# Second model of a two-model forward pass: four banks for the query turns, block-diagonal compressed keys, up products by feature, and splits moved ahead of other work

**Profile.** How to read it: one execution, slowest core, us unless ns; L and a number is a source line. 1 busy time by engine, 2 the same in 40 slices (tenths; PEclk the granted TensorE clock), 3 DMA queues, 4 the chain that set the end, 5 groups by cost and what they waited for, 6 DMA issues and landing times.

```text
span 1726.6 us, 29988 instructions
## 1 busy us (share of the span) xinstructions
PE 1667.6 (97%) x12916; PEld 1533.8 (89%) x12916; DVE 1137.8 (66%) x1615; ACT 893.8 (52%) x1172; POOL 345.9 (20%) x395
## 2 busy tenths in 40 slices
PE   8999999999999997999999999999999999999998
PEld 7989999888999986789998888999977898899998
DVE  5557689756776679577666566767676766654455
ACT  6555545545556664455545555555544645444444
POOL 1212799401460006200000013010005300000000
PEclk9999999999999999999999999999999999999999
DMA  7445547565445553445554534755535622455551
GB/s 251 139 145 160 195 160 244 168 197 171 160 159 171 175 199 123 139 151 195 176 192 144 172 122 103 241 174 193 186 131 174 193 81 93 148 195 194 182 184 50
DMA packets 203396, 286.21 MB, mean 166 GB/s; under 512 B 6432, under 2 KB 162272, under 8 KB 203264
## 3 DMA queue, kind: packets, MB, share of 16 engines
q1 hardware_dynamic: 197584, 272.25, 47.8%
q0 software_dynamic: 2224, 5.75, 1.4%
q10 hardware_dynamic: 3456, 6.29, 1.1%
HBM read 279.03 MB, written 5.24 MB: 165 GB/s over the span
## 4 chain that ended last, share of the span: by engine, by line
PE 85%; DVE 9%; ACT 3%; issue 2%; POOL 1%; DMA 0%; ACTq 0%; SPq 0%; POOLq 0%; DVEq 0%
PE ps L107 84%; DVE wlo L119 3%; DVE arena L119 2%; ACT arena L113 1%; ACT whi L113 1%; PE ps L110 1%; DVE arena L137 1%; DVE xres L119 1%; POOL sm L119 1%; DVE arena L125 1%; DVE arena L131 0%; DVE sm L122 0%; DVE arena L122 0%; DVE arena L128 0%; DVE ol L119 0%
## 5 line engine op out<-in xcount | busy, mean ns | idle before, releaser
L119 DVE TENSOR_TENSOR wlo<-raw,whi 128x2048 fp32r<-128x2048 f32 (+2 forms) x259 | 603.5, 2337 | 271.9 <-ACT whi L113 271.7
L107 PE MATMUL ps<-xh,whi 128*128 128x256 f32 x2296 | 656.0, 286 | 3.8 <-DVE wlo L119 2.4
L107 PE MATMUL ps<-xl,whi 128*128 128x256 f32 x2296 | 651.4, 284 | 0.0
L107 PE MATMUL ps<-xh,wlo 128*128 128x256 f32 x2296 | 651.4, 284 | 0.0
L113 ACT ACTIVATE whi<-raw 128x2048 fp32r<-128x2048 f32 (+2 forms) x259 | 491.4, 1901 | 238.7 <-PE ps L107 235.2
L107 PEld LDWEIGHTS ps<-xh,whi 128*128 128x128 f32 x2296 | 441.7, 192 | 11.1 <-issue 5.0
L107 PEld LDWEIGHTS ps<-xl,whi 128*128 128x128 f32 x2296 | 441.9, 192 | 2.0 <-issue 0.2
L107 PEld LDWEIGHTS ps<-xh,wlo 128*128 128x128 f32 x2296 | 441.5, 192 | 0.1
L107 PE MATMUL ps<-whi,oh 128*128 128x512 f32 (+1 forms) x640 | 249.2, 389 | 0.7 <-ACT arena L113 0.7
L107 PE MATMUL ps<-wlo,oh 128*128 128x512 f32 (+1 forms) x640 | 247.2, 386 | 0.0
L107 PE MATMUL ps<-whi,ol 128*128 128x512 f32 (+1 forms) x640 | 246.6, 385 | 0.0
(11 more groups left out here) (150 smaller groups left out, 1690.5 us busy)
## 6 DMA issues: line engine op xcount, KB each, us to landing
raw<-in_ffn_w_up SPq DMA_DIRECT2D x88, 1024.0 KB, 5.1
raw<-in_ffn_w_down SPq DMA_DIRECT2D x44, 1024.0 KB, 4.9
raw<-in_sb_w_qkv SPq DMA_DIRECT2D x23, 1024.0 KB, 5.7
raw<-in_w_ffn_in SPq DMA_DIRECT2D x22, 1024.0 KB, 5.1
raw<-in_w_in SPq DMA_DIRECT2D x19, 1024.0 KB, 5.3
raw<-in_w_ffn_out SPq DMA_DIRECT2D x11, 1024.0 KB, 4.9
raw<-in_sb_w_o SPq DMA_DIRECT2D x8, 1024.0 KB, 4.9
raw<-in_sg_w_in SPq DMA_DIRECT2D x8, 1024.0 KB, 5.3
```

Of the source, the lines that this page charges most:

```text
L107: return NOP if self.e is None else self.e.matmul(*a, **k)
L119: return NOP if self.e is None else self.e.tensor_tensor(*a, **k)
```

**Timings so far.**

- median of 3 runs: 1727.94 us (1724.41 to 1728.23)
- profiled execution: its time, its span: 1728.38 us, 1726.6 us
- TensorE matmul busy: 1667.6 us, 97%
- TensorE weight load busy: 1533.8 us, 89%
- VectorE busy: 1137.8 us, 66%
- ScalarE busy: 893.8 us, 52%
- GpSimd busy: 345.9 us, 20%
- chain that ended last, by engine: TensorE 85%, VectorE 9%, ScalarE 3%, issue 2%, GpSimd 1%

**Task.**

```python
# x = first_block(...) ends with rmsnorm(x, final_norm_g); then, T = 256 tokens, 1024 features:
proj = rms_norm(x, g_mix) @ w_in
q_n, kc_n, vc_n, ks_n, vs_n, kw_n, vw_n, gate_n, q_m, k_m, v_m, gate_a, gate_b = split(proj)
# NSA: 8 heads in 2 groups of 4, head size 64; 15 compressed keys for each group
q = partial_rope(rms_norm(heads(q_n), q_gain))
kc = partial_rope(rms_norm(silu((blocks(kc_n) + pe_k) @ ck_w1) @ ck_w2, kc_gain))
vc = silu((blocks(vc_n) + pe_v) @ cv_w1) @ cv_w2
s_c = einsum('bgrtd,bgcd->bgrtc', q, kc) * ATTN_SCALE
p_c = masked_softmax(s_c, cmp_end <= t)
o_c = einsum('bgrtc,bgcd->bgrtd', p_c, vc)
y_nsa = g0 * o_c + g1 * o_selected + g2 * o_window
# MoBA: 8 heads, causal softmax attention over q_m, k_m, v_m
merged = sigmoid(gate_a) * (y_nsa @ w_up_nsa) + sigmoid(gate_b) * (y_moba @ w_up_moba)
x = x + merged @ w_out
```

**Patch.** Query turns: pairs 5 and 6 get PSUM banks 6 and 7 of their own instead of reusing 4 and 5, and are turned ahead of the `mix` projection. The compressed keys are stored block-diagonally by group, so that one matmul over all 128 rows gives the scores of both groups; 8 matmuls of 32 columns take the place of 16 of 16 columns over 64 rows, and a wait between the two groups goes. `merge_pe` loops over features outside and the two column blocks inside. Several high and low splits of weights change their place in the programs of ScalarE and VectorE: those of the value block ahead of the flattening of the compressed keys, those of the output projection ahead of the merge's own splits, and a call for a split ahead of the final norm's scaling.

```diff
@@ -1807,7 +1807,7 @@
         v = {"CM": carve(a2, 5632, 3, P), "CM2": carve(a2, 6016, 2, 16), "GG": carve(a2, 6048, 6, 64), "ROT": carve(a2, 6432, 2, 2, 8),
              "ROTC": carve(a2, 6464, 2, 8), "REP": carve(a2, 6480, 8, 16), "BDM": carve(a2, 6608, 8), "DUP": carve(a2, 6624, 2, P),
              "PE_T": carve(a2, 6880, 2, 16), "W2": carve(a2, 6912, 2, 2, 64), "PST": carve(a2, 7168, 2, P), "BD": carve(a2, 7424, 8, 64),
-             "KC": carve(a2, 7936, 2, 64), "VC": carve(a2, 8064, 2, 64), "KCT": carve(a2, 8192, 16), "HID": carve(a2, 8208, 2, 2, 30),
+             "KC": carve(a2, 7936, 2, 64), "VC": carve(a2, 8064, 2, 64), "KCT": carve(a2, 5376, 32), "HID": carve(a2, 8208, 2, 2, 30),
              "SCR": carve(a2, 8336, 256), "PS": carve(a2, 8600, 2, 256), "FG": carve(self.ar, 6144, D), "FG2": carve(self.ar, 7168, D)}
         for name, n in (("iv", 8), ("an", 24), ("sn", 24), ("cs", 24), ("rt", 24), ("pf", 3)):
             v[name] = self.small(name, n)
@@ -1962,6 +1962,9 @@
         self.turned_dve(dv, "second", 104)
         dv.wait_ge(*self.on("fn_rstd"))
         dv.tensor_scalar(rs[:, 2:4], rs[:, 2:4], 32.0, None, ALU.mult).then_inc(*self.up("fn", 2))
+
+    def x_norm_dve(self, dv):
+        v, rs = self.nsa_views(), self.small("rsf", 4)
         dv.wait_ge(*self.on("fn", 2))
         dv.wait_ge(*self.on("x_turned", "second", 7))
         for t in range(2):
@@ -1976,7 +1979,7 @@
     SQ_USE = {(name, t): 2 * i + t for i, name in enumerate(("qm", "km", "qn", "kvn")) for t in range(2)}
     SQ_KEY = [(name, t) for name in ("qm", "km", "qn", "kvn") for t in range(2)]
     BLOCK_BANKS = {"qm": (2, 3), "km": (0, 1), "vm": (6, 7), "qn": (2, 3), "kvn": (0, 1)}
-    QT_OUT = {3: ("qt_dve", 4), 4: ("qt_act", 5), 5: ("qt_dve", 4), 6: ("qt_act", 5), 0: ("qt_dve", 7), 1: ("qt_act", 7), 2: ("qt_dve", 7)}
+    QT_OUT = {3: ("qt_dve", 4), 4: ("qt_act", 5), 5: ("qt_dve", 6), 6: ("qt_act", 7), 0: ("qt_dve", 7), 1: ("qt_act", 7), 2: ("qt_dve", 7)}
     UNITS = ([(6 + h // 2, 10 + h // 2, h % 2, 8 + h, 4 + h, None) for h in range(8)]
              + [(r, 4, g, 4 * g + r, g, 1) for r in range(4) for g in range(2)]
              + [(r, 5, g, 4 * g + r, 2 + g, 2) for r in range(4) for g in range(2)])
@@ -2029,13 +2032,13 @@
         pe.wait_ge(*self.on("fl_cut"))
         self.heads_turn_pe(pe, V, 3, ("rope_moba",))
         self.heads_turn_pe(pe, V, 4, ("rope_moba",))
+        self.heads_turn_pe(pe, V, 5, ("vv_m", 0))
+        self.heads_turn_pe(pe, V, 6, ("vv_m", 1))
         w = self.tile(pe, "mix")
         pe.wait_ge(*self.on("head_out", "qn", 1))
         for k in range(KT):
             ins = self.mm3(pe, B[2][0:24, 0:256], w[0][:, k, :], w[1][:, k, :], self.xh[:, k, :], self.xl[:, k, :], k == 0, k == KT - 1)
         ins.then_inc(*self.up("tile", "mix"))
-        self.heads_turn_pe(pe, V, 5, ("qt_dve", 3))
-        self.heads_turn_pe(pe, V, 6, ("qt_act", 4))
         self.attend_pe(pe, N, V)
         for i in (1, 3):
             w = self.tile(pe, "mup", i)
@@ -2065,12 +2068,14 @@
 
     def merge_pe(self, pe, w, i, s):
         b = self.B[self.MERGE_BANK[i, s]]
-        for m in range(2):
-            c = slice((2 * s + m) * P, (2 * s + m + 1) * P)
-            for n, k in enumerate((0, 1, 2, 3) if i % 2 == 0 else (0, 2, 1, 3)):
-                pe.wait_ge(*self.on("ol", "y", 2 + k // 2 if i % 2 == 0 else k % 2))
-                kk = 4 + k if i % 2 == 0 else k
-                ins = self.mm3(pe, b[:, m * 256:(m + 1) * 256], w[0][:, k, c], w[1][:, k, c], self.oh[:, kk, :], self.ol[:, kk, :], n == 0, n == 3)
+        for n, k in enumerate((0, 1, 2, 3) if i % 2 == 0 else (0, 2, 1, 3)):
+            pe.wait_ge(*self.on("ol", "y", 2 + k // 2 if i % 2 == 0 else k % 2))
+            kk = 4 + k if i % 2 == 0 else k
+            for m in range(2):
+                o, c = b[:, m * 256:(m + 1) * 256], slice((2 * s + m) * P, (2 * s + m + 1) * P)
+                pe.matmul(o, w[0][:, k, c], self.oh[:, kk, :], start=n == m == 0, stop=False, skip_group_check=True)
+                pe.matmul(o, w[0][:, k, c], self.ol[:, kk, :], start=False, stop=False, skip_group_check=True)
+                ins = pe.matmul(o, w[1][:, k, c], self.oh[:, kk, :], start=False, stop=n == 3, skip_group_check=True)
         ins.then_inc(*(self.up("tile", "mup", i) if s else self.up("mup_half", i)))
 
     def y_turn_pe(self, pe, V, p):
@@ -2163,16 +2168,12 @@
             pe.wait_ge(*self.on("bd"))
             pe.wait_ge(*self.on("qt_dve", 0))
             pe.wait_ge(*self.on("qt_act", 1))
-            for g in range(2):
-                r_ = slice(64 * g, 64 * g + 64)
-                for t in range(2):
-                    for r in range(4):
-                        o = ((2 * t + g) * 4 + r) * 16
-                        ins = pe.matmul(side[:, o:o + 16], QT[r_, r, t * P:(t + 1) * P], N["KCT"][r_, :],
-                                        start=(g == t == r == 0), stop=True, skip_group_check=True)
-                ins.then_inc(*self.up("c_scores", g))
-                if g == 0:
-                    pe.wait_ge(*self.on("c_scores", 0))
+            for t in range(2):
+                o = side[:, t * P:(t + 1) * P].rearrange("p (g r c) -> p g r c", g=2, r=4)
+                for r in range(4):
+                    ins = pe.matmul(o[:, :, r, :], QT[:, r, t * P:(t + 1) * P], N["KCT"].rearrange("p (g c) -> p g c", g=2),
+                                    start=(t == r == 0), stop=True, skip_group_check=True)
+            ins.then_inc(*self.up("c_scores"))
 
         def c_turned():
             pe.wait_ge(*self.on("c_prob"))
@@ -2187,7 +2188,7 @@
 
         def compress(c, i):
             w = self.tile(pe, "cmp", c, i)
-            pe.wait_ge(*self.on("vv_m", 1))
+            pe.wait_ge(*self.on("qt_act", 6))
             for l in range(8):
                 o = (c * 16 + 8 * i + l) * 30
                 ins = self.mm3(pe, side[0:30, 256 * c:256 * c + 256], V["fh"][:, o:o + 30], V["fl"][:, o:o + 30], w[0][:, l, :], w[1][:, l, :],
@@ -2197,7 +2198,7 @@
         def gate(i, m):
             if m == 0:
                 self.w_gate = self.tile(pe, "gz", i)
-                pe.wait_ge(*(self.on("gz_out", i - 1) if i else self.on("vv_m", 0)))
+                pe.wait_ge(*(self.on("gz_out", i - 1) if i else self.on("qt_dve", 5)))
             ins = self.feat_major(pe, self.w_gate, m, 8, B[6][:, m * 256:(m + 1) * 256], self.xh, self.xl)
             if m == 1:
                 ins.then_inc(*self.up("tile", "gz", i))
@@ -2295,9 +2296,9 @@
         cuts("qm")
         ac.wait_ge(*self.on("x_norm"))
         squares("qm", 12, 8)
+        cuts("km")
         ac.wait_ge(*self.on("fl_in"))
         ac.activation(V["fh"][:, 0:960], self.ar2[:, 4608:5568], ACT_F.Copy).then_inc(*self.up("fh_cut"))
-        cuts("km")
         squares("km", 20, 8)
         cuts("vm")
         ac.wait_ge(*self.on("tile", "vm", 1))
@@ -2307,19 +2308,18 @@
         squares("qn", 0, 8)
         cuts("kvn")
         self.heads_turn_act(ac, V, 4)
+        self.heads_turn_act(ac, V, 6)
         squares("kvn", 8, 4)
         self.cut_hi(ac, ("mix",))
         ac.wait_ge(*self.on("tile", "mix"))
         ac.activation(V["GTF"], B[2][0:24, 0:256], ACT_F.Sigmoid).then_inc(*self.up("mix_sig"))
-        self.heads_turn_act(ac, V, 6)
         self.attend_act(ac, N, V)
         for i in (1, 3):
-            self.cut_hi(ac, ("mup", i))
-            for s in range(2):
-                s2 = i - 1 + s
+            self.cut_hi(ac, ("mup", 3) if i == 1 else ("proj", "second", 0))
+            for s2 in (i - 1, i):
                 ac.wait_ge(*self.on("gate_sum", s2))
                 ac.activation(self.xh[:, 2 * s2:2 * s2 + 2, :], V["GZ"][0][s2], ACT_F.Copy).then_inc(*self.up("oh", "second", s2))
-        for i in range(4):
+        for i in range(1, 4):
             self.cut_hi(ac, ("proj", "second", i))
 
     def heads_turn_act(self, ac, V, p):
@@ -2382,6 +2382,7 @@
                 gate_sig(1, 2 * n - 48)
                 gate_sig(1, 2 * n - 47)
         self.y_turn_act(ac, 1)
+        self.cut_hi(ac, ("mup", 1))
         for s in range(4):
             gate_sig(0, s)
 
@@ -2457,12 +2458,15 @@
             dv.wait_ge(*self.on("head_ss", *last))
             dv.tensor_scalar(rv, rv, 1.0 / 64, EPS, ALU.mult, ALU.add).then_inc(*self.up("turn_mean", h0))
 
+        self.cut_lo(dv, ("kc",), 0)
+        self.x_norm_dve(dv)
         self.cut_lo(dv, ("kc",))
         cuts("qm")
         dv.wait_ge(*self.on("gg_in5"))
         dv.wait_ge(*self.on("x_norm"))
         for t in range(2):
             heads("qm", 12, 8, t, 3)
+        self.cut_lo(dv, ("km", 0))
         KT2, PE_T = V["KT2"], N["PE_T"]
         for c in range(2):
             bv = B[4 + c][:, :].rearrange("p (g t) -> p g t", g=2)
@@ -2476,9 +2480,9 @@
                     bias = PE_T[:, c, 8 * hf:8 * hf + 8].unsqueeze(2).to_broadcast([P, 8, 15])
```

(22 more changed lines are left out.)

**Predicted.** The prediction took TensorE to bound the second model's mixer, busy all but a few short holes. Its terms, 1.0 + 3.3 + 0.7 + 1.2 + 4.0 = 10.2 us, gave 1717.7 us, range 1712.5 to 1723.0.

**Effect.** Run time stayed within half a per cent, down by 0.42%.

The changed kernel takes 1719.40 us (median of 5 runs, 1717.96 to 1720.51) against 1727.18 us before (median of 5 runs, 1724.41 to 1728.23): ratio 0.9958, 95% interval 0.9945 to 0.9970, so 7.8 us less where 10.2 were forecast.

The account below looks back on a forecast made before the run.

Parts of the forecast that it names:

- the compressed scores: In the 6.18 us row with the scores: fewer records save 2.6 us, the clock behind about 1.7 more; counted 4.0 us.
- the early turns: Ahead of the first scores: closing the 2.53 us hole saves about 2.4, the clock up to 1.7; 3.3 us counted.
- its other side: Attention loop: late VectorE or ScalarE opens TensorE holes with slow clock; three would give 1730.4 us; slower had chance 0.04.
- The value block's split ahead of the flattening: Ahead of the value block: the split comes before the flattening of compressed keys, closing the 1.01 us hole; 1.0 us saved.
- Merges by feature and the earlier output split: In the tail: up products by feature save 0.70 us and the earlier output split 1.20 us.
- the split "ahead of the final norm's scaling": Mixer's first hole, 1.63 us: should stay, because the split asked for was already made by the last feed-forward layer.

**Why the prediction was nearly right, and which terms were wrong.**

The forecast was 1717.7 us, 10.2 below before; measured were 1719.4, 7.8 below in time and 7.0 by the trace. The direction and the mechanism held (TensorE is the bound, and the gain is its holes, its records and its clock), but two terms were off in opposite directions: the compressed scores gave 1.35 us more than forecast, and the early turns lost 2.06 us where 3.3 were to be saved. Part of the closeness of the total is that luck.

**The main cause of the gain: the compressed scores.** Eight matmuls of 32 columns in place of sixteen of 16 shorten the stretch with the scores from 11.01 to 5.66 us, 5.35 us where 4.0 were forecast; this part alone in the kernel before gave the same 5.35 us and a ratio of 0.9967. The rest of the stretch, gate matmuls, fell from 4.83 to 3.12 us, the 1.7 us that the forecast named as possible. The row itself fell from 6.18 to 2.54 us, 3.64 where 2.6 were counted: the forecast left the remaining 22 records at the row's old mean of 0.163 us each, in which the slow clock was already, and they took 0.115. By the granted clock before, 0.73 on average over the row and 0.63 over the rest of the stretch, about 3.5 of the 5.35 us are the clock's; this is an estimate from these figures. Sixteen matmuls over full rows, without the wait between the groups, brought back 38 records, the clock of 0.50 and the time of before (ratio 0.9995). So the gain comes from running eight wider matmuls instead of sixteen narrow ones, more through the clock than through work saved; number and width were not tried apart.

**The step that failed: the four banks.** The forecast was that turning pairs 5 and 6 early, in banks of their own, saves 3.3 us, by closing the hole ahead of the first scores and by the clock behind it. The hole did close (2.53 to 0.44 us) and the clock behind it stayed up, but the banks cost 2.06 us net: with the turns put back into the old banks, the mixer took 214.06 us instead of 216.12. Against that kernel, and from the first query block on, TensorE came 3.6 us sooner to the turn of pair 0 (after 80.5 us instead of 84.1). That turn waits for ScalarE's SiLU, which came 1.6 us sooner (82.8 instead of 84.4), and for GpSimd's scaling and rotation of the heads, which came 5.8 us later (83.7 instead of 77.9). It stood idle 3.38 us there and then ran at the clock of 0.50: 2.60 us more up to the compressed scores. The prediction had named this as its other side (late engines in the loop, holes with a slow clock behind) but looked at ScalarE and VectorE. It did not weigh GpSimd, whose chain in the kernel before ended 3.8 us ahead of that turn (1354.68 against 1358.47), and which is busy for all 3.60 us of the window behind the hole on which the forecast rests. Running 24 gate matmuls ahead of that turn closed the hole to 0.50 us, kept the clock at 1.00 and brought the kernel to 1712.97 us, ratio 0.9929: 5.44 us less up to the last part of the mixer. That shows that the idle stretch and its clock ate the gain. GpSimd is not alone in it: with its two powers left out the hole was still 1.57 us, ended by ScalarE.

**GpSimd became slower too.** Its ten instructions took 22.1 us in the changed kernel and 17.2 with the turns put back, and they began 0.9 us later, counted from the first query block. The traces show why: VectorE's splits lie elsewhere beside them. Two of the ten raise to a power, and the second of these took 2.27 us in the kernel before and 3.41 after, where a split of VectorE was running as it began:

```profile
1338.79 2.27 POOL L119 TENSOR_TENSOR arena<-arena,mhalf 128x12 f32<-128x12 f32 x1
```

```profile
1334.42 2.29 DVE L119 TENSOR_TENSOR wlo<-raw,whi 128x2048 fp32r<-128x2048 f32 x1 [0.33 <-ACT whi L113]
...
1335.44 3.41 POOL L119 TENSOR_TENSOR arena<-arena,mhalf 128x12 f32<-128x12 f32 x1
```

From 1335.44 to the split's end are 1.27 us, and the power took 1.14 longer. The other instructions show the same. Where no split ran as it began, a scaling took 1.47 us and a rotation 0.58 to 0.61; in the changed kernel two scalings took 3.23 and 3.59 us and two rotations 2.60 and 2.70, each begun in a split, and each longer by the split's rest less 0.13 to 0.16 us. With the powers left out, the multiplication in place of the first, begun in a split, took 2.19 us, and the second, free of one, 0.21. In all, six of the ten began well inside a split in the changed kernel, and three with the turns put back. The Trainium skill, "SBUF — State Buffer", section "Who interferes with whom", states that a VectorE instruction with two SBUF inputs contends with a GpSimd instruction that reads SBUF, and that issue order decides who blocks. The split reads `raw` and `whi`, both in SBUF, and wherever the split came first the traces agree. The other way round they agree only in part: a split that began 0.01 us behind a rotation took 2.74 us instead of 2.28, but one that began 0.33 us into a power took its usual 2.28. The collisions also differ between executions: in the kernel before, the ten took 20.1 us, and with the scores alone changed, where these engines' programs up to there are almost those of before, 17.5.

**What held.** TensorE's holes closed where the splits came earlier. The value block's split ahead of the flattening closed its hole of 1.01 us; with the turns put back, where only this part acts on the way to the first scores, that way is 1.34 us shorter. Merges by feature and the earlier output split gave 2.24 us where 1.9 were forecast, with the holes of 0.70 and 1.20 us gone. And the split "ahead of the final norm's scaling" moved nothing: VectorE's instructions are in the same order there, since the split asked for was long made, and the hole ahead of the first query block is 1.63 us before and after.

**What to carry to other kernels.**

Before closing a hole, list every engine that must be done at the next meeting point, the slow side engine too, with its slack; here, in the profile before, GpSimd had a slack of 3.8 us and ScalarE none, and what a faster TensorE gained came back as a hole with a slow clock behind it. Where a wait can't be shortened, move independent matmuls ahead of it: here that turned the early turns' loss of 2.1 us into a gain of 3.4. And merge runs of tiny matmuls into fewer, wider ones: here the clock that they cost, in the run and behind it, was worth more than the matmuls themselves.

**What the runs showed of the hardware.**

The granted clock can fall with TensorE busy throughout: in both profiles with 38 short records in a row (16 matmuls of 16 columns over half rows, and over full rows) it fell to 0.50 in the row, and in none of the five with 22 (8 of 32 columns) did it fall. Idle holes of 0.50, 1.57 and 1.63 us were followed by a clock of 1.00. Those of 2.53 and 2.54 us were followed by means of 0.53 (before) and 0.72 (turns put back) over the next 3.6 us, that of 3.38 us by 0.50 over 3.5 us. In the last merges, with holes of at most 0.6 us, the clock fell in some profiles (0.57 and 0.60 in a 4 us window) and not in others of the same instructions. The Trainium skill, "TensorE: Matmul & The Clock Gate", section "Part 1: The HAM clock gate (the "warmup" mystery)", gives TensorE two levels of clock, 1.2 and 2.4 GHz; the windows at 0.50 and 1.00 agree, and those between are stretches that hold both.

GpSimd's instructions lengthen by nearly the whole rest of a VectorE split in which they begin: 2.19 us instead of 0.21 for a multiplication of 128 x 12 elements begun 2.12 us ahead of the split's end.
